# Sample attention issued later, cache copies moved into the convolution, and the second norm computed in place

### What does this kernel compute?

```python
def decoder_layer(x, pos, conv_prev, kv_prev, ...):
    z = x @ w_in                                   # conv B | conv C | conv h | q,k,v of 3 groups | gates
    yc, conv_state = short_conv(gb, gc, hc, conv_prev, conv_w)      # B * causal conv3(C * h)
    for gi, (window, dil) in enumerate(((128, 1), (512, 4), (2048, 16))):
        ...                                        # dilated attention; prompt: own keys, sample: the cache and 8 new
        # sample: new_kv = concat(cache, new)[-window:]
    ya = merge of the three groups, weighted by their log-sum-exps
    gates = sigmoid(z[..., -2 * D_MODEL:] + b_gate)
    mixed = gates[..., :D_MODEL] * (yc @ w_conv_out) + gates[..., D_MODEL:] * (ya @ w_attn_out)
    x1 = layer_norm(ALPHA * x + mixed @ w_o, ln1_g, ln1_b)
    hid = square(relu(x1 @ w_up))
    x2 = layer_norm(ALPHA * x1 + hid @ w_down, ln2_g, ln2_b)
    return x2, conv_state, kv_new
```

### Which lines change?

The second norm is scaled and biased in place in `X1[tt]`, which has one buffer per tile, and y is stored from there; `yst` is gone, and so is ScalarE's wait on a store's landing. The sample-attention steps are dealt out from cost 60 instead of 20. Of the 96 copies, eight are now tied to convolution steps and one instead of six to a gate step; 54 instead of 57 are in the channel mix, at 7.7 instead of 7.2 us apart in PE work, and from the end of the output projection rather than from the first "d" step. In the last two slices twelve "u" steps rather than ten come before the first "d" step, and each "d" step takes two more along until none is left.

```diff
--- before.py
+++ after.py
@@ -282,7 +282,6 @@
         ar.free(Wo, *xf, *x1b)
         wup_t.append(ar.alloc(BF16, KC, 512))
         wdn_t.append(ar.alloc(BF16, 4, D))
-        yst = [ar.alloc(F32, D) for _ in range(4)]
 
 
         def u_info(u):
@@ -305,8 +304,8 @@
                     at += 1
             return out + fill[at:]
 
-        SAM_FROM, SAM_TAIL = 20.0, 30.0
-        MIX_COPIES, COPY_US = 57, 7.2
+        SAM_FROM, SAM_TAIL = 60.0, 30.0
+        MIX_COPIES, COPY_US = 54, 7.7
         COST = {"qk": 3.5, "v": 0.9, "kp": 3.5, "vp": 0.9, "c": 5.2, "c0": 0.3, "ct": 0.2}
 
         L = []
@@ -484,12 +483,10 @@
         for G in range(1, 6):
             FM += [("u", G, fi, bi) for fi in range(4) for bi in range(NB)]
             FM += [("d", G, tt) for tt in range(NT)]
-        FM += [("u", G, fi, 0) for fi in range(4) for G in (6, 7)]
-        for bi, (t0, n) in enumerate(BLOCKS):
-            for j, tt in enumerate(range(t0 // 128, (t0 + n) // 128)):
-                if bi + 1 < NB:
-                    FM += [("u", G, j, bi + 1) for G in (6, 7)]
-                FM.append(("d", 7, tt))
+        ups = [("u", G, fi, bi) for bi in range(NB) for fi in range(4) for G in (6, 7)]
+        FM += ups[0:12]
+        for tt in range(NT):
+            FM += ups[12 + 2 * tt:14 + 2 * tt] + [("d", 7, tt)]
         WOD, UPN, DNN = {}, {}, {}
         for x in FM:
             if x[0] == "wo":
@@ -508,7 +505,7 @@
         FMC = set()
         spent, paid = 0.0, 0.0
         for at, x in enumerate(FM):
-            if at < FM.index(("d", 0, 0)) or x[0] not in ("u", "d"):
+            if at < FM.index(("ln", NT)) or x[0] not in ("u", "d"):
                 continue
             if spent >= paid and spent < MIX_COPIES * COPY_US:
                 FMC.add(x)
@@ -1107,11 +1104,9 @@
             act.activation(lns[i % 4][:, 14:15], lns[i % 4][:, 13:14], AF.Sqrt, bias=epsb[:, 0:1]).then_inc(S["sq"], 1)
 
         def act_y(tt):
-            if tt >= 4:
-                act.wait_ge(S["d_yst%d" % (tt % 4)], 16 * (tt // 4))
             act.wait_ge(S["rc"], 2 * NT + tt + 1)
             act.wait_ge(S["gm"], NT + tt + 1)
-            act.activation(yst[tt % 4], X1[tt], AF.Copy, scale=lns[(NT + tt) % 4][:, 14:15]).then_inc(S["ap"], 1)
+            act.activation(X1[tt], X1[tt], AF.Copy, scale=lns[(NT + tt) % 4][:, 14:15]).then_inc(S["ap"], 1)
 
         def act_out():
             for x in FM:
@@ -1467,7 +1462,7 @@
                         dve.reciprocal(l[:, 14:15], l[:, 14:15]).then_inc(S["rc"], 1)
             for tt in range(POOL_Y, NT):
                 dve.wait_ge(S["ap"], NT + tt + 1)
-                dve.tensor_tensor(yst[tt % 4], yst[tt % 4], lnt[:, 1, :], ALU.add).then_inc(S["bl"], 1)
+                dve.tensor_tensor(X1[tt], X1[tt], lnt[:, 1, :], ALU.add).then_inc(S["bl"], 1)
 
         KPN = (128, 512, 256)
         POOL_Y = NT - 2
@@ -1559,7 +1554,7 @@
             pool.wait_ge(S["d_lnt"], 64)
             for tt in range(POOL_Y):
                 pool.wait_ge(S["ap"], NT + tt + 1)
-                pool.tensor_tensor(yst[tt % 4], yst[tt % 4], lnt[:, 1, :], ALU.add).then_inc(S["bt"], 1)
+                pool.tensor_tensor(X1[tt], X1[tt], lnt[:, 1, :], ALU.add).then_inc(S["bt"], 1)
 
         def pool_w(n):
             kind, g = PIECES[n]
@@ -1667,7 +1662,10 @@
                     LC["S", u] = ("S", u, 1, 3)
                 if u < 7 or u in (8, 10, 12):
                     LC["PT", u] = ("PT", u, 1)
-            for f in range(6):
+            for i in range(4):
+                for bi in (1, 3):
+                    LC["c", i, bi] = ("cB", i, bi)
+            for f in range(1):
                 LC["g", f, 2] = ("g3", f, 2)
 
             sp.dma_start(out=identf, in_=identf_d).then_inc(S["d_const"], 16)
@@ -1727,7 +1725,7 @@
                 sp.wait_ge(S["bt"], NT + tt + 1)
             else:
                 sp.wait_ge(S["bl"], tt - POOL_Y + 1)
-            sp.dma_start(out=y_o[tt * 128:(tt + 1) * 128, :], in_=yst[tt % 4]).then_inc(S["d_yst%d" % (tt % 4)], 16)
+            sp.dma_start(out=y_o[tt * 128:(tt + 1) * 128, :], in_=X1[tt]).then_inc(S["d_yst%d" % (tt % 4)], 16)
 
         def sp_tb(bi):
             t0, n = BLOCKS[bi]
```

### What does the profiler show before the change?

The page is one execution under the profiler, slowest core; times in us unless marked ns, Lnnn a source line. Parts: engine busy times, 40 slices in busy tenths (PEclk is TensorE's granted clock), DMA queues, the critical chain, the costliest instruction groups (busy, mean ns, idle before and its releaser), DMA issues.

```text
span 1264.3 us, 22485 instructions; the slowest of 8 cores (1243.5 to 1264.3 us)
## 1 busy us (share of the span) xinstructions
PE 1120.5 (89%) x7256; PEld 572.1 (45%) x7256; DVE 702.2 (56%) x1220; ACT 446.0 (35%) x908; POOL 262.3 (21%) x246
## 2 busy tenths in 40 slices
PE   4999998887688789999998888999999999989385
PEld 1557664463334344444443444444444444434143
DVE  2464557745655764544449875554536272736178
ACT  0314455354333333423325664222231405033143
POOL 4463223401323340010003442000000000002042
PEclk9999999998688899999999999999999999999798
DMA  9966767866847479999867646999999999999984
GB/s 162 202 123 155 167 159 129 181 176 121 132 100 139 87 148 164 156 163 164 156 150 201 182 116 106 158 162 162 168 166 167 165 169 165 174 154 167 204 224 166
DMA packets 59285, 199.51 MB, mean 158 GB/s; under 512 B 6338, under 2 KB 18882, under 8 KB 53668
## 3 DMA queue, kind: packets, MB, share of 16 engines
q0 software_dynamic: 17344, 70.82, 38.7%
q1 hardware_dynamic: 26768, 103.31, 36.7%
q10 hardware_dynamic: 15060, 23.93, 6.0%
HBM read 249.12 MB, written 106.89 MB: 282 GB/s over the span
## 4 chain that ended last, share of the span: by engine, by line
PE 44%; DMA 34%; DVE 9%; issue 5%; ACT 5%; POOL 1%; ACTq 0%; DVEq 0%; SPq 0%; POOLq 0%
DMA kv2048s<-c 31%; PE ps L604 21%; PE ps L638 4%; PE ps L885 4%; PE ps L848 3%; PE ps L755 2%; PE ps L868 2%; PE ps L662 2%; PE ps L656 1%; DMA y<-arena 1%; DMA arena<-xmt 1%; PE ps L677 1%; DMA k2048p<-arena 1%; PE ps L763 1%; DVE arena L1336 1%
## 5 line engine op out<-in xcount | busy, mean ns | idle before, releaser
L604 PE MATMUL ps<-arena 128*128 128x512 bf16 (+3 forms) x1824 | 350.1, 349 | 38.5 <-DMA arena<-xmt 18.3
L868 PE MATMUL ps<-arena 128*128 128x512 bf16 (+1 forms) x1280 | 243.4, 349 | 20.1 <-ACT arena L1146 18.9
L604 PEld LDWEIGHTS ps<-arena 128*128 128x128 bf16 x1824 | 162.6, 101 | 217.7 <-issue 84.2
L885 PE MATMUL ps<-arena 128*128 128x512 bf16 x1088 | 241.9, 383 | 10.8 <-DVE arena L1445 6.8
L868 PEld LDWEIGHTS ps<-arena 128*128 128x128 bf16 x1280 | 115.3, 98 | 143.0 <-issue 24.5
L1146 ACT ACTIVATE arena<-ps 128x512 f32<-128x512 f32 (+1 forms) x160 | 82.9, 529 | 250.1 <-PE ps L868 249.2
L885 PEld LDWEIGHTS ps<-arena 128*128 128x128 bf16 x1088 | 106.7, 99 | 140.0 <-issue 16.7
L1457 DVE TENSOR_TENSOR arena<-ps,arena 128x512 f32<-128x512 f32 x204 | 139.7, 690 | 51.4 <-PE ps L885 30.8
L1445 DVE TENSOR_TENSOR arena<-arena 128x512 bf16<-128x512 f32 (+1 forms) x80 | 54.8, 685 | 152.0 <-ACT arena L1146 152.0
L997 ACT ACTIVATE arena<-ps,arena 128x256 bf16<-128x256 f32 x192 | 75.4, 475 | 113.8 <-DVE arena L1260 102.6
L1360 DVE TENSOR_TENSOR arena<-ps,arena 128x512 f32<-128x512 f32 x64 | 41.2, 686 | 94.5 <-PE ps L755 65.8
(11 more groups left out here) (137 smaller groups left out, 1085.6 us busy)
## 6 DMA issues: line engine op xcount, KB each, us to landing
kv2048s<-c SPq DMA_DIRECT2D x64, 1020.0 KB, 23.9
arena<-kv POOLq DMA_DIRECT2D x24, 1024.0 KB, 17.5
kv512s<-c SPq DMA_DIRECT2D x16, 1008.0 KB, 13.8
arena<-xm ACTq DMA_DIRECT2D x17, 512.0 KB, 5.9
y<-arena SPq DMA_DIRECT2D x17, 512.0 KB, 8.2
arena<-wup POOLq DMA_DIRECT2D x8, 1024.0 KB, 20.3
arena<-wdn POOLq DMA_DIRECT2D x8, 1024.0 KB, 20.6
osc<-arena ACTq DMA_DIRECT2D x16, 264.0 KB, 4.3
```

The source lines that it names most:

```text
L604: m = pe.matmul(ps[B.bank(key)][:, 0:n], w[:, kc, :], xsrc[:, kc, tok], start=(kc == 0), stop=(kc == KC - 1))
L868: m = pe.matmul(ps[B.bank(x)][:, 0:n], wup_t[G % 2][:, kc, fi * 128:(fi + 1) * 128], x1B[bi][:, kc, :], start=(kc == 0), stop=(kc == KC - 1))
L885: m = pe.matmul(ps[B.bank(key)][:, :], hid[sl % 2][bi][:, fi, tt % 4 * 128:tt % 4 * 128 + 128], wdn_t[sl % 2][:, fi, hf * 512:(hf + 1) * 512],
```

### How long did it take before?

| | before |
|---|---|
| time, median of 3 (lowest, highest) | 1266.45 us (1265.87, 1278.28) |
| the profiled execution: its time | 1265.38 us |
| its span (slowest core, core 3) | 1264.3 us |
| spans of cores 0 to 7 | 1254.4, 1245.8, 1243.5, 1264.3, 1261.7, 1245.1, 1252.7, 1263.0 us |
| busy: PE, DVE, ACT, POOL | 1120.5 (89%), 702.2 (56%), 446.0 (35%), 262.3 us (21%) |
| chain that ended last, by engine | PE 44%, DMA 34%, DVE 9%, issue 5%, ACT 5% |
| chain, largest lines | DMA kv2048s<-c 31%, PE ps L604 21% |
| bytes moved | 199.51 MB, mean 158 GB/s |

### What did the forecast say?

PE was taken to set the pace from the gates to the end, except for one hole; 18.9 + 3.5 + 3.5 + 2 = 28 us, less 1, gave 27 us net and 1239 us, range 1227 to 1251.

### Did it help?

Faster: a run takes 1.0% less time than it did.

The changed kernel took 1255.85 us (median; 1252.35 to 1256.18), the kernel before 1268.68 us over the runs measured beside it. The ratio is 0.9896, with a 95% interval of 0.9858 to 0.9935: about 1% faster. The forecast was 1239 us, and its range ended at 1251.

The account below looks back on a forecast made before the run.

Parts of the forecast that it names:

- I count zero: Convolution: fewer sample-attention steps there give a few us, which late loads may take back; counted as zero.
- This hole closes: Last stage, about 1175 to 1195 us on core 3: PE's 18.9 us wait for ScalarE's squares goes, wholly on the path.
- three smaller terms: Last stage: 3.5 us from one more "u" pair, 3.5 us from a lower clock, 2 us from the w_down wait.
- The 4.0 us wait for w_down: Last stage: contention, eased by copies being fewer and wider apart there; half of it counted, 2 us.
- The new order of the last two slices: Ahead of the first "d" after the hole: one more "u" pair, 3.5 us, against the 4.5 us wait for VectorE's squares.
- The two slow sets of matmuls: After the hole: two sets of 16 matmuls in about 5.3 us instead of 3.45; about 3.5 us lost to lower clock.
- I take off 1 us: The end: stores can still queue behind the last copies, which now start further from the end; 1 us off the gain.
- Copies in the convolution: Convolution: eight copies leave the DMA engines almost full, slowing weight loads and read-backs; relieving the gates brings little.
- The strongest way to the other side: Convolution: copies delay weights and cache tiles, PE loses 25 to 30 us; time about 1265 us; within 1% given 0.09.
- 56 us for eight copies: Convolution: copies at about 7 us each, added to 71 us of DMA time in 120, less some three cache loads.

### Why was the prediction wrong?

**The main cause.** On the mean core the changed kernel gained 32 us from the output projection to TensorE's (PE's) last matmul, lost 22 us ahead of it and 5 us behind it. Most of the 22 us is there because sample attention's steps had been moved deeper into the gates. With the sample steps alone put back where they were, the kernel took 1241.3 us against 1255.85, and the output projection began 16.0 us sooner. The other 6 us or so are the cache copies moved into the convolution.

The prediction had expected a few us from moving the sample steps, which late loads might take back: "I count zero". That is the step that failed. It looked only at whether cache loads would be late or DMA be relieved. It did not ask what each step makes other engines do, and where that falls. Sample attention works in four batches, and the exponential of a batch takes ScalarE from the gates for 4.7 us, and the later and tighter spacing of the steps put it in three batches where PE had too little work to bridge it.

Gate step by gate step against the kernel with the steps back: 5.0 us more at batch 2 and 5.0 at batch 3 (less than 1 us each for the transposes' own matmuls), 8.6 around the changeover from convolution to gates, where batch 1's exponential now falls (4.6 before the first gate step, 4.0 in the two behind it); 4.2 us of an older loss are saved. That makes 14.4 of 16.6 us.

The 8.6 us at the changeover are only in part slow DMA (PE waited 2.5 us there for weights on core 7): with the copies in their old places that wait is gone, and the moved sample steps still cost 6.6 us there (23.6 us from the end of the convolution to the third gate step, against 17.0 with the second norm alone changed). What points to the exponential's place more than the transposes' is a kernel in which only the transposes of batches 2 and 3 and one value step were moved a gate step later: the stretch from the end of the convolution to the output projection stayed at 203.9 us against 203.7, and 3.07 us of waiting stood at the same place, before a gate projection. No run moved the exponentials alone.

**Luck.** The kernel with the sample steps back, at 1241.3 us, comes near the forecast of 1239 in part by luck: there too the slowest core gained more up to PE's last matmul than was counted (35.4 us against 28), and a longer end and the moved copies, neither counted at its price, took about as much back.

**"This hole closes", 28 us in all.** The hole is the time in the last stage in which PE waits for ScalarE, which waits for a store of y to land; the prediction took it as gone, with three smaller terms. Right, and a little small: from the output projection to PE's last matmul the mean core gained 32.0 us, the core that was slowest before 35.5 us against the one that is slowest after. The 4.0 us wait for w_down, of which the prediction counted half, went wholly. The new order of the last two slices was counted with 3.5 us; with the old order in the changed kernel this stretch took 565.0 instead of 557.9 us, so it is worth 7.1 us there, but the end takes 5.2 of them back. The two slow sets of matmuls, counted with 3.5 us, are in the trace with 5.22 and 5.30 us. The hole was unequal, 9.8 to 21.0 us by core, and with it went half of the spread between the cores' spans (20.8 to 10.6 us; 9.6 with the norm in place alone).

**"I take off 1 us" for the end.** Too small: the tail, from PE's last matmul to the end, grew by 5.4 us (mean 10.9 to 16.3). The worry was right in kind and named the wrong engine: stores do not queue last in the changed kernel, VectorE does, at about 4.9 us a tile. With the old order of the last two slices the tail was 11.1 us again and the kernel took 1257.3 us, since PE ended later: the new order is worth nothing that can be measured.

**Copies in the convolution.** The prediction saw in them only a risk and no use, and gave them no term. In fact much of the gain from closing the hole hung on them. With the second norm in place alone the kernel took 1252.9 us: PE gained 23.7 us, and 14.5 us of them came back as a wait at the end for copies and stores to land. With the copies alone put back in the changed kernel it took 1273.6 us, with a tail of 33.0 us. The price: with the sample steps back, the kernel with moved copies begins its output projection at 659.2 us, the one with the norm in place alone at 653.4 us, 5.8 us later; with the 16.0 us of the sample steps that makes up the 22 us. With the sample steps moved it is the same up to the third gate step, 499.4 us against 493.4 without copies in the convolution. That the output projection then begins at 675.2 against 676.7 us has another reason: with the copies back among the gates, beside the moved cache loads, PE waits 4.0 to 6.1 us for the gates' weights on every core, and 9.2 us go there. So with the copies in their old places the moved sample steps cost even more, 23.3 us (653.4 to 676.7). The chain of waits before had shown it: 31% of it was cache copies, and the store that held ScalarE stood behind them.

**The strongest way to the other side**, copies delaying the convolution's weights by 25 to 30 us, came about in its kind but not in its size: about 6 us. The DMA engines were not almost full in the convolution, as the prediction's count of 56 us for eight copies had it, but busy 0.76 of the 120 us.

### What carries over to other kernels?

Closing a wait on a DMA landing wins only what the DMA queue can give: look at how long the DMA engines would be busy after compute has ended, and move transfers forward together with the fix. When steps of a side task are dealt out among a main task by an even cost, look where its longest step on each engine falls and which piece of the main task has to bridge it; a shift of the pitch can cost more than the step's own work. And when a step moves "for nothing", its price still needs a row.

### What did the runs show of the hardware?

Behind the end of nearly all compute, copies and stores moved 289 and 297 GB/s on a core (with the norm alone in place, and with the old copies), with the DMA engines busy 0.87 and 0.90 of the time. In the last stage, at 1150 to 1175 us, the same engines at 0.95 to 0.96 moved 160 to 170 GB/s. So a backlog at the end drains faster than the rate before it tells. It is not the silence of the compute engines that does it: with the sample steps back (core 6), PE was busy 22.23 and VectorE 23.03 of the 25 us in which 327 GB/s were moved. The last copy was issued at 1200.87 us there, and stores of y followed. Whether the larger part of stores in the traffic is the reason was not tried.

```profile
1150.00:1175.00 25.00, 25.00 (x118) 11.37 (x116) 17.31 (x30) 11.28 (x18) 9.06 (x4) 1.00 0.95 162
1200.00:1225.00 25.00, 22.23 (x127) 10.89 (x125) 23.03 (x39) 9.13 (x19) 12.00 (x6) 1.00 0.99 327
```

Short waits had a price behind them: after a wait of 3.07 us, 16 matmuls took 5.24 instead of 3.62 us, at a granted clock of 0.67 (562 to 567 us, core 7 of the changed kernel; 1.00 from 550 to 558). After the wait of 18.91 us in the kernel before, a set of 16 took 5.22 us, no more than that.
